# The running sums of stick-breaking attention: one float32 product, or two float32r products of split operands

### What does this kernel compute?

```python
def block(args):                       # per block of 128 queries
    z = jnp.einsum('bqhd,bkhd->bhqk', qb, k).astype(jnp.float32) * scale
    mask = k_idx[None, :] < q_idx[:, None]
    sp = jnp.where(mask, jax.nn.softplus(z), 0.0)
    tail = lax.cumsum(sp, axis=sp.ndim - 1, reverse=True) - sp
    log_a = jax.nn.log_sigmoid(z) - tail
    a = jnp.where(mask, jnp.exp(log_a), 0.0).astype(v.dtype)
    return jnp.einsum('bhqk,bkhd->bqhd', a, v)
```

### What was edited?

The softplus is written twice: once in float32, and once rounded into float32r as a high part. Their difference is the low part. The exact 0/1 triangle and the ones are copied into float32r once. The running sums are then the products of these steps with both parts, four float32r matmuls per head in place of two float32 ones, and they wait for the low part.

```diff
-ROUNDED = ("oT", "cT", "later", "a2")
+ROUNDED = ("oT", "cT", "later", "a2", "steps", "sp2")
...
-                          ("z", (2, 2, 384)), ("t", (2, 384)), ("a", (2, 384)))
+                          ("z", (2, 2, 384)), ("t", (2, 384)), ("a", (2, 384)), ("steps", (2, P)), ("sp2", (2, 2, 384)))
...
                 def sums(j):
-                    pe.wait_ge(of("sb_sp"), j + 1)
+                    pe.wait_ge(of("sb_sp_parts"), j + 1)
                     if j >= 1:
                         pe.wait_ge(of("sb_t"), j)
                     for e in range(2):
-                        r, sp_ = ps[:, 4 + e, :], R["sp"][:, e]
-                        pe.matmul(r[:, 0:384], R["own"][:, 3, :], sp_[:, 0:384], start=True, stop=False)
-                        last = pe.matmul(r[:, P:T], col("ones"), sp_[:, T:T + P], start=False, stop=True)
+                        r, (hi, lo) = ps[:, 4 + e, :], (R["sp2"][:, part, e] for part in range(2))
+                        pe.matmul(r[:, 0:384], R["steps"][:, 0, :], hi, start=True, stop=False)
+                        pe.matmul(r[:, 0:384], R["steps"][:, 0, :], lo, start=False, stop=False)
+                        pe.matmul(r[:, P:T], R["steps"][:, 1, :], hi[:, T:T + P], start=False, stop=False)
+                        last = pe.matmul(r[:, P:T], R["steps"][:, 1, :], lo[:, T:T + P], start=False, stop=True)
                     last.then_inc(of("sb_r"), 1)
...
+                dve.tensor_copy(R["steps"][:, 0, :], R["own"][:, 3, :])
+                dve.tensor_copy(R["steps"][:, 1, :], col("ones"))
...
                     dve.wait_ge(of("sb_l"), j + 1)
                     if j >= 1:
                         dve.wait_ge(of("sb_r"), j)
+                    dve.scalar_tensor_tensor(R["sp2"][:, 0], z, 0.0, R["lz"], ALU.max, ALU.add)
                     dve.scalar_tensor_tensor(R["sp"], z, 0.0, R["lz"],
                                              ALU.max, ALU.add).then_inc(of("sb_sp"), 1)
+                    dve.wait_ge(of("sb_sp"), j + 1)
+                    dve.tensor_tensor(R["sp2"][:, 1], R["sp"], R["sp2"][:, 0].bitcast(F32), ALU.subtract)\
+                       .then_inc(of("sb_sp_parts"), 1)
                     if j + 1 < pairs:
                         take(j + 1)
                     if j >= 1:
```

### What did one profiled run look like?

The page is one execution under the profiler, slowest core; times in us unless marked ns, Lnnn a source line. Parts: engine busy times, 40 slices in busy tenths (PEclk is TensorE's granted clock), DMA queues, the critical chain, the costliest instruction groups (busy, mean ns, idle before and its releaser), DMA issues.

```text
span 2739.2 us, 32208 instructions
## 1 busy us (share of the span) xinstructions
PE 2461.3 (90%) x10416; PEld 1678.3 (61%) x10416; DVE 1915.0 (70%) x3841; ACT 1178.3 (43%) x2586; POOL 855.8 (31%) x700
## 2 busy tenths in 40 slices
PE   8999999999989999998998787789988998777688
PEld 7888788888778877986544333334765454333244
DVE  7885588888768875654676767666667676776675
ACT  4446744444564456563333333333453333323334
POOL 0005400000230026754333333444433333333442
PEclk9999999999999999999999889999999999999999
DMA  6654365556425553448999999999639999999996
GB/s 209 189 180 139 117 198 190 172 192 190 158 70 195 188 163 127 165 142 331 420 418 421 417 419 415 414 414 420 205 142 413 420 421 421 417 420 417 411 414 265
DMA packets 142240, 783.39 MB, mean 286 GB/s; under 512 B 15904, under 2 KB 16416, under 8 KB 76576
## 3 DMA queue, kind: packets, MB, share of 16 engines
q0 software_dynamic: 73728, 536.90, 47.4%
q1 hardware_dynamic: 65648, 237.45, 26.1%
q10 hardware_dynamic: 2736, 7.46, 0.9%
HBM read 780.69 MB, written 1.05 MB: 285 GB/s over the span
## 4 chain that ended last, share of the span: by engine, by line
PE 48%; DMA 22%; issue 9%; DVE 8%; ACT 7%; POOL 6%; another core or an unknown queue 0%; POOLq 0%; ACTq 0%; SPq 0%; DVEq 0%
DMA arena<-experts,arena 22%; PE ps L717 11%; PE ps L1300 6%; PE ps L1303 6%; PE ps L718 6%; PE ps L695 5%; PE ps L696 5%; PE ps L697 5%; POOL ring_lo L401 4%; DVE arena L2723 2%; ACT row L1912 2%; POOL arena L2840 1%; PE ps L1258 1%; ACT arena L1905 1%; ACT L1903 1%
## 5 line engine op out<-in xcount | busy, mean ns | idle before, releaser
L2723 DVE SCALAR_TENSOR_TENSOR arena<-arena,ps 128x1024 f32<-128x1024 f32 x512 | 616.4, 1219 | 370.3 <-DMA arena<-experts,arena 354.0
L1300 PE MATMUL ps<-arena,row 128*128 128x512 f32 x1024 | 568.3, 638 | 197.3 <-ACT row L1912 190.3
L2840 POOL DMA_INDIRECT arena<-experts,arena x512 | 485.3, 948 | 761.4 <-PE ps L1303 508.9
L1303 PE MATMUL ps<-arena,row 128*128 128x512 f32 x1024 | 549.7, 620 | 0.0
L717 PE MATMUL ps<-hT,ring_hi 128*128 128x512 f32 x1408 | 503.4, 400 | 2.9 <-DVE hT L2239 2.7
L394 ACT ACTIVATE ring_hi<-ring 128x1024 fp32r<-128x1024 f32 x408 | 429.8, 1058 | 172.4 <-PE ps L697 127.4
L1300 PEld LDWEIGHTS ps<-arena,row 128*128 128x128 f32 x1024 | 198.2, 202 | 474.5 <-ACT row L1912 259.5
L401 POOL TENSOR_TENSOR ring_lo<-ring,ring_hi 128x1024 fp32r<-128x1024 f32 x139 | 334.5, 2416 | 235.0 <-ACT ring_hi L394 212.7
L718 PE MATMUL ps<-hT,ring_lo 128*128 128x256 f32 x1408 | 395.9, 281 | 0.0
L1303 PEld LDWEIGHTS ps<-arena,row 128*128 128x128 f32 x1024 | 205.5, 201 | 266.4 <-issue 266.4
L401 DVE TENSOR_TENSOR ring_lo<-ring,ring_hi 128x1024 fp32r<-128x1024 f32 x269 | 324.1, 1228 | 18.3 <-ACT ring_hi L394 17.6
(11 more groups left out here) (350 smaller groups left out, 3599.4 us busy)
## 6 DMA issues: line engine op xcount, KB each, us to landing
ring<-stream SPq DMA_DIRECT2D x424, 512.0 KB
arena<-experts,arena POOLq DMA_INDIRECT x512
row<-rows_in ACTq DMA_DIRECT2D x11, 512.0 KB, 5.2
arena<-stream SPq DMA_DIRECT2D x8, 512.0 KB, 5.8
queries_in_ring_hi<-stream SPq DMA_DIRECT2D x8, 512.0 KB
queries_in_w<-stream SPq DMA_DIRECT2D x4, 512.0 KB, 7.8
queries_in_h_lo<-stream SPq DMA_DIRECT2D x4, 512.0 KB, 5.3
x<-x_in SPq DMA_DIRECT2D x1, 1024.0 KB, 5.3
```

What stands on the lines that cost most here:

```text
L1300: lower = pe.matmul(ps[:, 2 * tb, :], diag, v[:, 0:HALF], start=first, stop=end)
L1303: pe.matmul(ps[:, 2 * tb + 1, :], diag, v[:, HALF:D], start=first, stop=end)\
L2723: last = dve.scalar_tensor_tensor(u, u, 1.0, h, ALU.mult, ALU.mult, accum_out=R["a"][:, n % 2, k:k + 1])
L2840: pool.indirect_dma_start(R["held"][:, g % HELD, :], None, experts, bass.IndirectOffsetOnAxis(ap=idx[:, n % 2, k:k + 1], axis=0))\
```

### How fast was the old version?

| | before |
|---|---|
| median of three runs | 2739.67 us |
| the profiled execution's own span | 2739.2 us |
| TensorE matmul busy | 2461.3 us (90%) |
| VectorE busy | 1915.0 us (70%) |
| ScalarE busy | 1178.3 us (43%) |
| GpSimd busy | 855.8 us (31%) |
| start of the first and of the last running-sum product | 244.8 and 316.8 us |

### What was expected?

The prediction took eight serial turns as the bound, TensorE's sums last before the subtraction by only 1.1 us, with VectorE's added passes outlasting that. About 1.2 + 4.2 + 1.6 = 7 us on 2739.7 gave 2746.7 us, range 2743 to 2751.

### Faster or slower?

About level: a run takes 0.16% more time than it did.

The changed kernel takes 2745.36 us (median of 12 runs, 2741.34 to 2747.79), the kernel before 2740.41 us (12 runs beside it, 2739.45 to 2744.04): 4.95 us more, a ratio of 1.0016 with a 95% interval of 1.0008 to 1.0023. It is slower, by less than 0.2%. The profiled execution has a span of 2745.4 us against 2739.2, 6.2 us more; 0.9 us of that had already gathered when the first softplus started (244.63 against 243.75 us).

A forecast was written before the change was run, and what follows sets the result against it.

The forecast's parts named there:

- VectorE's work and the shorter sums would end about together: In a turn, VectorE's own work would end at 267.8 us, past the old 266.97, and the sums about then.
- TensorE's saving would be mostly hidden: In each turn, the time saved on the running sums would mostly not shorten the turn, which grows by about 0.85 us.
- forecast 0.5 to 1.0 us of saving: In each turn's running sums on TensorE, 0.5 to 1.0 us of the 2.0 us would go.
- The middle turns, forecast at 5 x 0.85 = 4.2 us: Five turns between the first and the last, each growing by about 0.85 us, 4.2 us together.
- 0.6 with nothing disturbed: Growth of one turn, 0.6 us, if nothing disturbs the passes; over 1 if GpSimd stretches the new subtraction.
- 2.62 + 1.95 = 4.57 us: VectorE's own work in a turn from softplus on: 2.62 us plus about 1.95 for two added passes, ending at 267.8.
- The first turn, forecast at 1.2 us: The first of the stage's eight turns would cost about 1.2 us more.
- waits for weights might absorb the first turn's share: Waits for streamed weights in other turns would absorb the first turn's cost; part of the 3.8 us case, 2743.5 us.
- The last turn, forecast at 1.6 us for three slow passes: In the last turn three slow VectorE passes stand before the sums, costing about 1.6 us.
- The sum of 7 us: Whole stage: first turn about 1.2, five middle turns 4.2, last about 1.6 us; the layers behind it are serial.
- The chance of 0.66 for a loss of over 0.2%: Whole kernel: slower 0.66, within 0.2% 0.30, faster by over 0.2% 0.04.
- The way named as the strongest to end there: Not slower by 0.2%: undisturbed passes, first turn's share absorbed, about 5 x 0.6 + 0.8 = 3.8 us, 2743.5 us; within 0.2%: 0.30.

### Why was the prediction right, and which of its terms were not?

The main cause, shown: the two passes over 128x768 that VectorE makes more in each turn, one for the rounded softplus and one for the low part, stand ahead of everything else that VectorE does in the turn, and lengthen the loop. With these passes and the old float32 product the kernel took 2750.83 us, 10.1 us more than the 2740.71 us of the kernel before beside it; with the new product on the high part alone and without the passes 2740.03 us, no more than before; with both 2745.36 us against 2740.41. The passes act in two ways. In the middle turns (from one of VectorE's subtractions of r to the next) they act mostly through VectorE's own line of work: when the low part was still made but not waited for, a middle turn remained at 10.02 us, against 10.17 with the wait and 9.72 before the change. So 0.30 us of the growth are VectorE's line and 0.15 us TensorE's wait for the low part. In the first turn (from the first softplus to the first subtraction) and in the last, where VectorE has one pair of copies fewer to make behind the passes, that wait counts for more: without it the first turn was 1.91 us (1.04 us of them by way of TensorE's clock, see below) and the last 0.68 us shorter.

*That VectorE's work and the shorter sums would end about together, and TensorE's saving would be mostly hidden.* The first half is right: in the turn that was read they end at 271.02 and 270.96 us. The sums went from 1.93 to 1.29 us per turn, within the forecast 0.5 to 1.0 us of saving. The second half holds only against the kernel before, where the turn grew in spite of the saving. With the new product and no added passes, a loop over two turns (ScalarE and GpSimd splitting the streamed weights, then the projection) holds the kernel; the sums stand in it once, and 0.62 us are gained in two turns. With the passes, the shorter sums are not hidden but worth more: 0.64 us in every middle turn (10.81 to 10.17), 4.3 us from the first softplus to the last subtraction, and 5.2 us between the medians (10.1 less 4.95), since otherwise TensorE's 1.93 us behind the low part would end after VectorE's own work. So the product pays back about half of what its operands cost.

*The middle turns, forecast at 5 x 0.85 = 4.2 us.* Too large: they cost 5 x 0.45 = 2.2 us. The mechanism was right, the size not, for two reasons. In the turn that was read the growth is 0.61 us, the forecast's "0.6 with nothing disturbed", and not 0.85. The 0.85 came from 2.62 + 1.95 = 4.57 us for VectorE's own work; it took 4.28 (266.74 to 271.02), since the two passes added 1.82 us and the copies behind them ran 0.16 us closer together. Nor did GpSimd stretch the pass that makes the low part, which took 0.96 us in every turn. And one turn was read, the short one of a pair: before the change the steps alternated between 9.54 and 9.99 us, and after it all of them are 10.17. In the long ones, where TensorE had been waiting for weights, the growth is only 0.19. That wait, in the kernel before, stands in the step behind the turn that was read:

```profile
268.12 0.36 PE L695 MATMUL ps<-hT,ring_hi 128*128 128x256 f32 x1 [0.39 <-POOL ring_lo L401]
```

*The first turn, forecast at 1.2 us.* It cost 2.25 us, and the step behind it another 0.36. The forecast left out TensorE's clock. TensorE stood idle for 3.22 us ahead of the first sums instead of 1.36, and the granted clock was 0.50 from 248 to 254 us. With products that nobody reads in that gap the clock stayed at 1.00, the first turn took 4.27 us instead of 5.31, so that it cost 1.21 us, which is the term forecast, and the step behind it was 10.18 us against 10.97, so that 1.83 us of the loss belong to the clock. With the clock up that step is 0.43 us shorter than the 10.61 us of the kernel before, where VectorE had waited 1.00 us for the projection: part of the first turn's cost is made good there, as the forecast allowed when it said that waits for weights might absorb the first turn's share. The Trainium skill, TensorE: Matmul & The Clock Gate, section "What's actually happening", says that the low clock is the default state and activity releases it, with two levels and none between; the trace agrees on the two levels, with stretches at 0.50 and at 1.00, and the clock rose again at about 254.3 us, after TensorE had worked without a pause from 247.5 us on; no run here shows a default.

*The last turn, forecast at 1.6 us for three slow passes.* It cost 0.34 us. One pass was slow, 1.93 us, and the two behind it took 0.95 and 0.96. GpSimd's operation in progress ended at 319.49 us (309.76 + 9.73), and only the pass that had begun before then was held. It was 0.29 us shorter than the one slow pass of the kernel before (2.22 us), and the 1.86 us that the two other passes add came mostly out of VectorE's wait for TensorE, 1.96 us before (317.64 us) and 0.73 now: -0.29 + 1.86 - 1.23 = 0.34. The timeline of the changed kernel, GpSimd's line, VectorE's three passes and its subtraction:

```profile
309.76 9.73 POOL L401 TENSOR_TENSOR ring_lo<-ring,ring_hi 128x1024 fp32r<-128x1024 f32 x4 [5.10 <-ACT ring_hi L394]
...
318.38 1.93 DVE L2357 SCALAR_TENSOR_TENSOR sp_at<-arena 128x768 fp32r<-128x768 f32 x1 [4.82 <-issue]
...
320.23 0.95 DVE L2358 SCALAR_TENSOR_TENSOR arena<-arena 128x768 f32<-128x768 f32 x1
...
321.21 0.96 DVE L2361 TENSOR_TENSOR sp_at<-arena,sp_at 128x768 fp32r<-128x768 f32 x1
...
323.70 0.95 DVE L2370 TENSOR_TENSOR arena<-arena,ps 128x768 f32<-128x768 f32 x1 [0.73 <-PE ps L858]
```

The sum of 7 us was thus a little over the measured 4.95: 2.2 instead of 4.2 in the middle and 0.3 instead of 1.6 at the end, with 1.4 us of unforeseen loss (2.25 + 0.36 against 1.2) at the beginning. That the time fell inside the forecast's range, 2743 to 2751 us, is thus owed in part to luck: the errors have opposite signs. The chance of 0.66 for a loss of over 0.2% was on the wrong side of its bound: the loss is 0.16%, and the interval, 0.08 to 0.23%, reaches just over 0.2%. The way named as the strongest to end there, undisturbed passes, a smaller last turn and a first turn made good by later waits for 3.8 us, is close in its sum; but the first turn and the step behind it cost 2.61 us, and the middle turns 2.2 instead of its 3.0.

Open: the changed kernel's profiled execution was 0.9 us late before the first softplus, of which the two copies of the steps and what follows them explain at most 0.3 us (0.71 us were there at 197.8 us, ahead of the copies); it was not followed further, and other profiled executions were early or late by as much.

### What carries over to other kernels?

A product on operands that must be split costs the splitting: count the passes on the engine that makes the parts, and ask whether that engine has idle time in front of the product, not only what the matrix engine saves. Where turns alternate, read a short one and a long one, since a loop over two turns lends slack to one of them only. When a change makes TensorE wait longer, add what its clock will do, and look at that wait first where the stage starts.

### What did the runs show of the hardware?

VectorE's passes over two tensors in SBUF and GpSimd's low part of the weights hold each other up by whole operations, not by shares. In the last turn of the changed kernel VectorE's first pass, the high part, started during GpSimd's operations and ended 0.82 us after them (320.31 against 319.49); in the kernel before, the softplus in its place took 2.22 us and also ended 0.82 us after GpSimd's (314.89 against 304.67 + 9.40 = 314.07). In all six kernels that were run this pass, 0.96 us long when alone, started 0.46 to 2.06 us before GpSimd's end, took 1.27 to 2.87 us and ended 0.81 to 0.83 us after it. In the middle turns it is the other way round: VectorE's low-part pass started first, at 268.60, and took its usual 0.96 us, and GpSimd's two operations that began at 269.10 took 5.07 us together instead of 4.73. Here is GpSimd's timeline, first of the changed kernel in a middle turn, then of the kernel before in its last turn:

```profile
269.10 5.07 POOL L401 TENSOR_TENSOR ring_lo<-ring,ring_hi 128x1024 fp32r<-128x1024 f32 x2 [5.17 <-ACT ring_hi L394]
...
304.67 9.40 POOL L401 TENSOR_TENSOR ring_lo<-ring,ring_hi 128x1024 fp32r<-128x1024 f32 x4 [5.26 <-ACT ring_hi L394]
```

The Trainium skill, SBUF — State Buffer, section "SBUF: two separate sides", states it for a VectorE instruction with two SBUF inputs against a GpSimd instruction that reads SBUF: whichever starts first gets the shared ports for the whole instruction, and the other is blocked. These rows agree with it.

A float32r product of 128 columns is not dear here: in a row of four, the 128-column matmuls start 0.06 us apart (270.06 and 270.12) and the 384-column one takes 0.17 us to the next (269.89 to 270.06). A head's sums took 0.62 us (269.61 to 270.23) as four float32r matmuls and 0.97 us (264.86 to 265.83) as two float32 ones, each of which the trace shows as two.

TensorE's granted clock fell after one wait of 3.22 us in the changed kernel (0.50 from 248 to 254 us) and after one of 3.23 us with the added passes and the old product (0.52 and 0.63 in the two stretches from 246 to 250 us, then 1.00 again). With the low part made but not awaited it fell after waits of 1.36 and 1.26 us with 1.4 us of work between them (0.53 from 246 to 248 us). It stayed at 1.00 in the kernel before, where a wait of 1.36 us was followed by 2.9 us of work and a wait of 0.97 us, and with the new product on the high part alone, where a wait of 1.36 us, 2.2 us of work and a wait of 1.62 us followed one another. What decides between these cases is not shown.
